# Modulation rows of two residual blocks: 32 more units accumulated on VectorE

### What is the reference?

```python
D_MODEL, SEQ, CTX_LEN, DEPTH, N_MOD = 1024, 512, 256, 2, 6
# first block, layer l                     w_ada: (2, 1024, 6144)
mod = silu(c) @ w_ada[l] + b_ada[l]
sh1, sc1, gt1, sh2, sc2, gt2 = split(mod, 6)
h = rms_norm(x, g_norm1[l]) * (1.0 + sc1) + sh1
u = h @ w_in[l] + b_in[l]
...
merged = (sigmoid(gate_mla) * (y_mla @ w_branch_mla[l])
          + sigmoid(gate_sb) * (y_sb @ w_branch_sb[l]))
x = x + gt1 * (merged @ w_out[l])
h = rms_norm(x, g_norm2[l]) * (1.0 + sc2) + sh2
up = causal_depthwise_conv(h @ w_up[l], w_conv[l], b_conv[l])
a, v_ff = split(up, 2)
x = x + gt2 * ((silu(a) * v_ff) @ w_down[l])

# second block, layer i                    w_mod: (2, 1024, 6144)
mod_x = silu(c) @ w_mod[i] + b_mod[i]
mod_c = silu(c_ctx) @ w_mod[i] + b_mod[i]
...
```

### What was edited?

Units of a block that is listed in `MOD_ACC` are now sums: besides `(1, 1, 0)` to `(1, 1, 2)` also `(1, 0, 2)`, `(2, 0, 0)`, `(2, 1, 1)` and `(2, 1, 2)`, 32 units more. For `(2, 0, 0)` VectorE keeps two accumulators, one per condition; `(2, 1, 1)` and `(2, 1, 2)` are summed for `x` alone. Blocks are handed out in a new order: one in each merge, the rest in the feed forwards and the stage behind. In a merge VectorE no longer does modulation work while it passes slabs, but after each merged column. The rows of the context tiles move down by 64 bytes in SBUF.

```diff
@@ -216,8 +216,9 @@
     XS = {"x": X, "c": XC}
-    STATS = {"x": (SV, SY, ST, SR), "c": tuple(at(f"ctx_stat{i}", 52 + i, [CTX]) for i in range(4))}
-    HC = {c0: [at(f"hc_{x}{c0}", kb, [KD, CTX], F32R) for x, kb in (("h", c0), ("l", c0 + 8))] for c0 in (0, 56)}
+    STATS = {"x": (SV, SY, ST, SR), "c": tuple(at(f"ctx_stat{i}", 51 + i, [CTX]) for i in range(4))}
+    LINE = 64 / KB
+    HC = {c0: [at(f"hc_{x}{c0}", kb - LINE, [KD, CTX], F32R) for x, kb in (("h", c0), ("l", c0 + 8))] for c0 in (0, 56)}
     FIRST = MOD_COLS
@@ -246,8 +247,13 @@
     sl = [at(f"sl{i}", 52 + 2 * i, [SEQ]) for i in range(2)]
+    acc_at = {kb: at(f"mod_acc{kb}", kb, [MOD_COLS]) for kb in (16, 56, 64, 72)}
+    MOD_ACC = {of: [acc_at[kb] for kb in kbs] for of, kbs in
+               {(1, 0, 2): (16,), (1, 1, 0): (56,), (1, 1, 1): (64,), (1, 1, 2): (72,), (2, 0, 0): (56, 64),
+                (2, 1, 1): (16,), (2, 1, 2): (64,)}.items()}
+    ACC_BEFORE = {(2, 0, 0): ((1, 1, 0), (1, 1, 1))}
+    one_of_two = small[:, 45:48]
     Y = at("Y", 64, [KD, SEQ])
-    mod_acc = [at(f"mod_acc{i}", 56 + 8 * i, [MOD_COLS]) for i in range(2)]
     SPAN = SEQ + PAD + CTX
@@ -573,37 +574,33 @@
                 pe.matmul(PS[:, b, :], const("ident"), cst[:, 0:512], start=True, stop=True)
-        queue, pace = [], [0, 1]
-        def start_mods(b, l, every):
-            blocks = range(1 if (b, l) == (1, 0) else 0, MOD_BLOCKS)
-            if summed_mod((b, l)):
-                for k in blocks:
-                    for r in range(KD):
-                        queue.append(("sum", (b, l, k), r))
-                        if r in (1, 3) and k > blocks[0]:
-                            queue.append((("total", "turn")[r // 2], (b, l, k - 1), None))
-                rest = ("rest", None, None)
-                queue.extend([rest, ("total", (b, l, blocks[-1]), None), rest, ("turn", (b, l, blocks[-1]), None)])
-            else:
-                for k in blocks:
-                    for r in range(KD):
-                        queue.append(("rows", (b, l, k), r))
-                        if r == 0 and k > blocks[0]:
-                            queue.append(("turn", (b, l, k - 1), None))
-                queue.extend([("rest", None, None), ("turn", (b, l, blocks[-1]), None)])
-            pace[:] = 0, every
+        queue = []
+        def start_mods(*blocks):
+            main, side = [], {}
+            rest = ("rest", None, None)
+            for of in blocks:
+                if side and of not in MOD_ACC:
+                    main.extend([rest] * 3)
+                main.extend(("sum" if of in MOD_ACC else "rows", of, r) for r in range(KD))
+                if of in MOD_ACC:
+                    side[len(main) + 1] = ("total", of, None)
+                side[len(main) + (3 if of in MOD_ACC else 1)] = ("turn", of, None)
+            for i in range(max(side) + 1):
+                queue.extend([main[i] if i < len(main) else rest, side.get(i, rest)])
         def mod_total(block_of):
             job = ("mod", *block_of)
             begin(job, "mod")
             pe.wait_ge(*ready("mod_sum", block_of, KD - 1))
-            for j in range(4):
-                mm = pe.matmul(PS[32 * j:32 * j + 1, bank_of[job], :], const("ones", 0, 1),
-                               mod_acc[block_of[2] % 2][:, 512 * j:512 * (j + 1)], start=True, stop=True,
-                               skip_group_check=True)
+            accs = MOD_ACC[block_of]
+            for v, acc in enumerate(accs):
+                column = const("ones", 0, 1) if len(accs) == 1 else one_of_two[:, 1 - v:3 - v]
+                for j in range(4):
+                    mm = pe.matmul(PS[32 * j:32 * j + len(accs), bank_of[job], :], column, acc[:, 512 * j:512 * (j + 1)],
+                                   start=v == 0, stop=acc is accs[-1], skip_group_check=True)
             mm.then_inc(*fill(job))
@@ -627,8 +624,7 @@
         def mods():
-            pace[0] += 1
-            if queue and pace[0] % pace[1] == 0:
+            if queue:
                 what, block_of, r = queue.pop(0)
@@ -1032,6 +1028,7 @@
         def merge(l):
             w_in, tag = a["w_in"][l], ("n1", l)
+            mods_at["merge", l] = len(slabs)
             for p in range(KD // 2):
@@ -1154,7 +1151,7 @@
         pe.wait_ge(*ready("c_act", 2))
-        start_mods(1, 0, 2)
+        start_mods((1, 0, 1))
         for l in range(DEPTH):
@@ -1162,6 +1159,7 @@
             stick_breaking(l)
             mla(l)
+            start_mods(*(((1, 0, 2),) if l == 0 else ((2, 1, 1), (2, 0, 2))))
             merge(l)
@@ -1174,12 +1172,10 @@
             norm_stat(("n2", l), KD - 1, SEQ)
-            if l == 0:
-                start_mods(1, 1, 2)
+            start_mods(*(((1, 1, 0), (1, 1, 1), (1, 1, 2), (2, 0, 0)) if l == 0 else ((2, 1, 0), (2, 1, 2))))
             ffn_1(l)
             if l == 0:
-                start_mods(2, 0, 2)
-                start_mods(2, 1, 2)
+                start_mods((2, 0, 1))
         assert not queue, queue
@@ -1234,10 +1230,11 @@
             return after(inst, "dve_chain", chain_n[0])
-        def ahead(key):
+        def ahead(key, mods=True):
             for k, i in slabs_ahead(key, done):
-                mod_work(done[0])
+                if mods:
+                    mod_work(done[0])
                 if by_pool(k):
@@ -1256,16 +1253,18 @@
         def mod_sum(block_of, r):
-            b, l, k = block_of
-            acc, c = mod_acc[k % 2][:, :], cact[b][:, r, 0:1]
             dve.wait_ge(*ready("mod_w_in", block_of, r))
             if r == 0:
-                if k >= 2:
-                    dve.wait_ge(*full(("mod", b, l, k - 2)))
-                one = dve.tensor_scalar(acc, mod_w[:, :], c, None, ALU.mult)
+                for old in ACC_BEFORE.get(block_of, ()):
+                    dve.wait_ge(*full(("mod", *old)))
             else:
                 dve.wait_ge(*ready("mod_sum", block_of, r - 1))
-                one = dve.scalar_tensor_tensor(acc, mod_w[:, :], c, acc, ALU.mult, ALU.add)
+            for v, acc in enumerate(MOD_ACC[block_of]):
+                c = cact[block_of[0]][:, r, v:v + 1]
+                if r == 0:
+                    one = dve.tensor_scalar(acc[:, :], mod_w[:, :], c, None, ALU.mult)
+                else:
+                    one = dve.scalar_tensor_tensor(acc[:, :], mod_w[:, :], c, acc[:, :], ALU.mult, ALU.add)
             one.then_inc(*mark("mod_sum", block_of, r))
@@ -1288,7 +1287,7 @@
             src = bank(job).rearrange("p (q j v) -> p j q v", q=4, j=4)
-            for v in range(b):
+            for v in range(1 if (b, l) == (2, 1) and k > 0 else b):
                 i = dve.tensor_tensor(MOD[b, l][:, 16 * k:16 * (k + 1), v].rearrange("p (j q) -> p j q", q=4),
@@ -1677,6 +1676,8 @@
         own(dve.memset(PS[:, 7, :], 0.0))
+        dve.wait_ge(*own(dve.memset(one_of_two, 0.0)))
+        dve.wait_ge(*own(dve.memset(one_of_two[:, 1:2], 1.0)))
         vec_columns(range(1))
@@ -1852,6 +1853,7 @@
             slot = {}
+            mods_before(("merge", l))
             def merged_low(j):
@@ -1859,10 +1861,10 @@
                 for j in (2 * p, 2 * p + 1):
-                    ahead(("gm", l, j))
-                    ahead(("gs", l, j))
-                ahead(("bm", l, p))
-                ahead(("bs", l, p))
+                    ahead(("gm", l, j), False)
+                    ahead(("gs", l, j), False)
+                ahead(("bm", l, p), False)
+                ahead(("bs", l, p), False)
                 for j in (2 * p, 2 * p + 1):
@@ -1877,17 +1879,20 @@
                     dve.tensor_tensor(o[:, :], o[:, :], s_[:, :], ALU.add).then_inc(*mark("merged", l, j))
                     merged_low(j)
+                    mod_work(number["bs", l, p] + 5 * (j % 2))
             def add_to_x(job, g, j):
                 dve.wait_ge(*full(job))
                 dve.scalar_tensor_tensor(X[:, j, :], bank(job), g, X[:, j, :], ALU.mult, ALU.add).then_inc(*empty(job))
             if l == 0:
-                mod_out(1, 0)
+                dve.wait_ge(*free(("mod_t", 1, 0, 1)))
             for j in range(KD):
                 ahead(("wo", l, j))
                 sum_squares(("n2", l), j - 1)
                 add_to_x(("wo", l, j), col(1, l, "x", 2, j), j)
+                if l == 0 and j == KD - 2:
+                    mod_out(1, 0)
             dve.wait_ge(*free(("wo", l, KD - 1)))
@@ -2578,7 +2583,7 @@
                 block_of, r, _ = unit = mod_units.pop(0)
                 if before:
-                    if summed_mod(before[0]):
+                    if before[0] in MOD_ACC:
                         sp.wait_ge(*ready("mod_sum", *before[0:2]))
```

More of the change, by code:

```diff
@@ L346, in write @@
     MOD_BLOCKS = 6 * D // MOD_COLS
-    def summed_mod(of):
-        return of[0:2] == (1, 1)
     mod_units, mod_events, mods_at = [], [], {}
```

### Where does the old version spend its time?

How to read it: one execution, slowest core, us unless ns; L and a number is a source line. 1 busy time by engine, 2 the same in 40 slices (tenths; PEclk the granted TensorE clock), 3 DMA queues, 4 the chain that set the end, 5 groups by cost and what they waited for, 6 DMA issues and landing times.

```text
span 3309.0 us, 38687 instructions
## 1 busy us (share of the span) xinstructions
PE 3192.8 (96%) x15592; PEld 2477.1 (75%) x15592; DVE 1551.6 (47%) x2190; ACT 1193.9 (36%) x1764; POOL 809.8 (24%) x399
## 2 busy tenths in 40 slices
PE   7999999999999999999999899999999979999998
PEld 4657778888665777777777477888888659868887
DVE  3572146353375124313288745322233889653234
ACT  3443244243444224323331244111112558632223
POOL 4302436654320433343401000000000039500000
PEclk9999999999999999999999999999999989999999
DMA  6413536653430554565335211212221110123332
GB/s 235 133 37 98 157 90 193 199 162 118 124 109 7 165 172 140 167 193 163 117 95 127 56 48 55 64 59 63 64 64 58 39 39 1 36 67 89 109 88 78
DMA packets 429892, 337.21 MB, mean 102 GB/s; under 512 B 16637, under 2 KB 411223, under 8 KB 417428
## 3 DMA queue, kind: packets, MB, share of 16 engines
q1 hardware_dynamic: 428272, 334.23, 33.1%
q0 software_dynamic: 1248, 0.46, 0.1%
q10 hardware_dynamic: 196, 0.07, 0.0%
HBM read 319.58 MB, written 2.10 MB: 97 GB/s over the span
## 4 chain that ended last, share of the span: by engine, by line
PE 62%; DVE 6%; ACT 2%; issue 1%; SPq 0%; DMA 0%; DVEq 0%; ACTq 0%
PE PS L432 17%; PE PS L433 17%; PE PS L434 17%; PE PS L806 1%; PE PS L615 1%; PE PS L521 1%; PE PS L574 1%; PE PS L1110 1%; PE PS L1079 1%; PE PS L1090 1%; PE PS L1111 1%; DVE both_tmp L1340 1%; PE PS L1080 0%; DVE stat_t L1317 0%; ACT sq L2036 0%
## 5 line engine op out<-in xcount | busy, mean ns | idle before, releaser
L432 PE MATMUL PS<-Hh,Wh 128*128 128x512 f32 x2208 | 880.6, 399 | 14.3 <-DVE Hl L1354 10.2
L433 PE MATMUL PS<-Hl,Wh 128*128 128x512 f32 x2208 | 866.2, 392 | 0.0
L2484 POOL TENSOR_TENSOR Wl<-raw,Wh 128x1024 fp32r<-128x1024 f32 (+2 forms) x254 | 614.2, 2424 | 1016.6 <-ACT Wh L2001 1016.6
L434 PE MATMUL PS<-Hh,Wl 128*128 128x512 f32 x2208 | 862.0, 390 | 0.0
L2001 ACT ACTIVATE Wh<-raw 128x1024 fp32r<-128x1024 f32 (+2 forms) x442 | 436.3, 987 | 389.7 <-PE PS L434 381.9
L432 PEld LDWEIGHTS PS<-Hh,Wh 128*128 128x128 f32 x2208 | 417.5, 189 | 129.2 <-issue 63.8
L434 PEld LDWEIGHTS PS<-Hh,Wl 128*128 128x128 f32 x2208 | 416.5, 189 | 90.4
L433 PEld LDWEIGHTS PS<-Hl,Wh 128*128 128x128 f32 x2208 | 417.7, 189 | 68.0 <-issue 3.4
L1246 DVE TENSOR_TENSOR Wl<-raw,Wh 128x1024 fp32r<-128x1024 f32 (+3 forms) x188 | 217.5, 1157 | 386.2 <-ACT Wh L2001 385.9
L1909 DVE SCALAR_TENSOR_TENSOR cv<-PS,vcols,cv 128x510 f32<-128x510 f32 (+1 forms) x176 | 123.8, 745 | 233.7 <-ACT cv L2408 233.7
L432 PE MATMUL PS<-g_h,Wh 128*128 128x512 f32 x528 | 207.6, 393 | 0.0
(11 more groups left out here) (374 smaller groups left out, 4852.0 us busy)
## 6 DMA issues: line engine op xcount, KB each, us to landing
raw<-in_ffn_w SPq DMA_DIRECT2D x108, 512.0 KB, 3.7
mod_w<-in_w_mod SPq DMA_DIRECT2D x48, 1024.0 KB, 5.3
raw<-in_w_up SPq DMA_DIRECT2D x88, 512.0 KB, 4.2
mod_w<-in_w_ada SPq DMA_DIRECT2D x40, 1024.0 KB, 4.9
raw<-in_w_in SPq DMA_DIRECT2D x62, 512.0 KB, 3.9
UQ<-U SPq DMA_DIRECT2D x128, 99.4 KB, 2.2
raw<-in_w_down SPq DMA_DIRECT2D x32, 384.0 KB, 3.0
raw<-in_conv_w_pw SPq DMA_DIRECT2D x24, 512.0 KB, 4.1
```

Of the source, the lines that this page charges most:

```text
L432: pe.matmul(o, wh, xh, start=start, stop=False, skip_group_check=True)
L433: pe.matmul(o, wh, xl, start=False, stop=False, skip_group_check=True)
L434: return pe.matmul(o, wl, xh, start=False, stop=stop, skip_group_check=True)
L2484: pool.tensor_tensor(low, src, high.bitcast(F32), ALU.subtract).then_inc(*mark("w_low_pool", one[0]))
```

### What were the times without the change?

| what | before |
|---|---|
| time, median of 3 runs | 3309.52 us (3305.43 to 3310.38) |
| the profiled execution's own time | 3310.92 us |
| its span in the trace | 3309.0 us |
| TensorE busy, granted clock | 3192.8 us (96%), 0.99 |
| VectorE, ScalarE, GpSimd busy | 1551.6, 1193.9, 809.8 us |
| L615, matmuls of the modulation rows, 512 records | 66.6 us |
| L2001, ScalarE's high part of a slab | 987 ns each |
| L2484, GpSimd's low part of a slab | 2424 ns each |
| VectorE in a merge, from the second branch product to the end of the low part of a column | 409.84 to 412.72 us |

### What happened to the run time?

The edit cost 0.82% of the run time.

The changed kernel takes 3335.83 us (median of 4 runs, 3333.68 to 3339.34) against 3309.02 us before (4 runs, 3305.43 to 3310.38): a ratio of 1.0082, 95% interval 1.0069 to 1.0095. It is 26.8 us slower. The kernel before is timed anew beside each round of runs and moves a little: 3309.02 us here, 3307.38 us beside the first four experiments, 3311.05 us beside the last.

The account below looks back on a forecast made before the run. TensorE, busy for 96% of the span with the chain through its matmuls, was taken to set the end. The sum was 3309.5 - 29 (matmuls) + 46 (merges) + 2 (double sums) = 3328 us, range 3304 to 3348.

Parts of the forecast that it names:

- Gain of 29 us by fewer matmuls: On TensorE, 32 units no longer done as matmuls save 34 us at 1.05 us each; folding returns about 5 us.
- 5 us for folding: On TensorE, five accumulated rows are folded by five groups of eight matmuls, costing about 5 us.
- 46 us lost in the merges by three waits each: In both merges, slabs 6, 14 and 20 wait behind late VectorE sums: 23 us a merge, 46 us for two.
- unit 0 is summed after column 0 is merged, and slab 6 is loaded behind it: In a merge, after slab 5's first half: about 15.5 us against 2.7 us of TensorE work; it idles about 13 us.
- The two later waits: In a merge, slab 14 waits for unit 4's sum and slab 20 for unit 7's; some 5 us missing each time.
- 2 us for the double sums in the first feed forward: In the first feed forward, double sums of 6 us a unit fill VectorE, costing 2 us more.
- VectorE's fill: In the first feed forward, the double sums, 6 us a unit, fill VectorE: 2 us more.

Follow-up runs that it names:

- the first four experiments: Changed kernel with one part undone each: merge sums at slabs 3303.45 us, first unit one call later 3322.73, one accumulator for (2, 0, 0) 3323.69, context tiles back 3342.34.
- the last: Changed kernel with merge sums at slabs, a stage's first unit one call later and one accumulator for block (2, 0, 0), all together: 3280.79 us.

### Why was the prediction right in its sum and wrong in several of its parts?

The forecast was 3328 us (3304 to 3348), slower than before; 3335.83 us was measured. The main cause is the one that was named: in the merges VectorE does the modulation sums too late, SyncE waits for them before it loads the next unit, and the weight slabs stand behind that wait. With the sums put back to the passing of the slabs, and nothing else changed, the kernel takes 3303.45 us: 32.4 us of the time hang on that one place (29.9 us of it stand in the two merges of the traces), more than the whole loss of 26.8 us.

- **Gain of 29 us by fewer matmuls: borne out.** 32 units at 1.05 us, less 5 us for folding. Where ten units only leave TensorE, in the second half of the ups of layer 1, the stage is 10.6 us shorter. With three causes of loss undone together (the sums back at the slabs, the first unit of a stage one call later, and one of the double block's two accumulators left out) the kernel takes 3280.8 us, 30.3 us under before in the same comparison. The parts give about the same: 28.4 us (33.6 less 5.2), plus 6.5 us from the context rows, less about 5 us of a pause that is left in the second feed forward, is 29.9 us. The price of the folds was not measured by itself.
- **46 us lost in the merges by three waits each: the mechanism was right, the count and the sizes were not.** The step that failed is "unit 0 is summed after column 0 is merged, and slab 6 is loaded behind it", with its 13 us. That took the queue of units to be empty when a merge begins. Four entries of the block before still lay in it (its transposes run at 296.61 us, 22 us into the merge), so the first unit was handed out four slabs later and the slab that waits for its sum was slab 10, for which there was time. The two later waits came, before slabs 14 and 20, though behind the sums of the third and the sixth unit and not of the fifth and the eighth. They left 4.9 to 5.2 us of idle time each (forecast: some 5 us), and beside them a slower TensorE clock, which the sum had left out: the granted clock was 0.95 in the first merge, which became 16.0 us shorter without its pauses of 10.2 us. Forecast 46, measured 32.4 us.
- **2 us for the double sums in the first feed forward: six times too small.** VectorE's fill was counted, and not the turn-taking: a unit's load of some 5 us and its double sum of 6.2 us cannot overlap, since there is one buffer, and in the last down projection of layer 0 they set a period of 11.0 us. In the ups a pair of slabs takes TensorE about as long (48 matmuls at 0.227 us, 10.9 us); in the down projection, where the last of these units fall, a column takes 7.5 us. With one of the two accumulators left out the kernel takes 3323.7 us, 12.1 us less.
- **Missed: the start of a stage.** Units are handed out from a queue that is called once behind each slab. The change hands out a stage's first unit at the first call and not at the second. Behind the first pair of slabs two calls come at once, so that the first two units lie one slab apart and TensorE waits 2.4 to 3.3 us for the second load, and the stage grows by 5.9 to 6.3 us. With the first unit one call later the kernel takes 3322.7 us, 13.1 us less.
- **Missed: the context rows, a gain.** The forecast gave no price to the 64 bytes. With the old place the kernel takes 3342.3 us, 6.5 us more; the matmuls concerned take 7.9 us more in the traces.

The account: 29 us gained on matmuls and 6.5 us on the context rows; 32.4 us lost in the merges, 12.1 us to the double sums, 13.1 us at the starts and about 5 us at the start that was not cured. That is 27 us, against 26.8 us measured, which is closer than the numbers warrant: each of them is uncertain by 3 to 6 us, and taken against the kernel before as it was timed beside each run (gain 8.1, losses 30.7, 10.5 and 11.5 us) they add up to some 21 us. That the forecast lay within 8 us of the measured time is owed in part to luck, errors that cancel: 13.6 us too much in the merges and a gain of 6.5 us not seen stood against 28 us of loss that were missed elsewhere (10.1, 13.1 and 5 us).

The second feed forward keeps its pause, a wait of 3.1 us for the fifth unit of a block whose list was opened before the merge: the run with the first unit one call later shifted only lists that begin with matmul units, and this one begins with sums. Its price of about 5 us is read from the stage's length alone (135.8 to 137.3 us in all runs, 130.9 us before, with as many matmul units); no run took the pause away.

### What carries over to other kernels?

When a load queue in program order waits for a consumer before it loads the next piece of side work, everything behind it inherits that consumer's lateness: work moved to an idle engine must be early enough for the queue, not merely fit into the engine's idle time. With one buffer, load and use add up; compare that sum with the shortest step of the main engine among all stages that the side work crosses. And read what a queue still holds when a stage begins before counting slots from its first instruction.

### What was not expected of the hardware?

- Where three wide matmuls alternate with three on context rows, beginning the context rows 64 bytes lower made the three wide ones start 0.68 us and not 0.70 us before the next context matmul, though neither their own operands nor the context matmuls' 0.28 us changed. Over 509 such places that is 7.9 us in the traces, and 6.5 us of 3342 us by the medians; at 174 places whose context rows did not move, the interval stayed at 0.70 us. The runs do not show by what mechanism.
- A pause of 5.0 us cost more than itself: the matmuls behind it started 0.42 us apart for some 5 us. In the first merge the two pauses held 10.2 us of idle time, and the merge became 16.0 us shorter (148.2 to 132.2 us) without them.
- The same sum over 2,048 columns took VectorE 2.35 us in the merges and about 3.1 us (6.16 us for two) in the down projection; no run isolates why.
